# One block for output projection with routing, experts and per-layer embedding, with the next stage's weights loaded and split early

## The edit

The last three stages share one block, with one set of kept tiles and semaphores. Waits on single semaphores stand where the barriers stood. Every block is opened with `no_gpsimd_drain=True`. `experts` loads its first expert's weights once the last output product is done (`mm_ok`), and splits its first six pieces before it waits for the rows. `embed` loads its weights once weight slot 0 is free, the projections of its first four tiles are made before the first tile's large product, and in the steady loop the projection runs three tiles ahead. The bodies of the stages lose one level of indentation; the diff is shown without regard to that, and cut.

```diff
-    def __init__(self, nc, stack, stage):
+    def __init__(self, nc, stack, stage, owner=None):
         self.nc, self.stack, self.stage, self.sems, self.held = nc, stack, stage, [], None
-
+        if owner is None:
         stack.callback(self.clear)
+        else:
+            self.sems = owner.sems
...
-        with nc.Block() as block:
+        with nc.Block(no_gpsimd_drain=True) as block:
...
                 steps(sp, step)
-                for v in range(NS):
-                    sp.wait_ge(h_out[v], NT // NS * 16)
-                    sp.wait_ge(n_out[v], NT // NS * 16)
...
-                    link(q, dve.tensor_tensor(dest[:], spot[:], total[:], ALU.add))
+                dve.tensor_tensor(dest[:], spot[:], total[:], ALU.add).then_inc(plan_ok, 1)
...
+            sp.wait_ge(mm_ok, NT)
                 load(0, 0)
+            sp.wait_ge(rows_in, 16)
                 load(1, 1)
+            sp.wait_ge(plan_ok, 1)
...
                 pool.wait_ge(scattered, 2 * NT * 16)
+            pool.wait_ge(plan_ok, 1)
                 pool.indirect_dma_start(rows_b[:], None, row_tok.rearrange("(r p) o -> r (p o)", p=P),
...
+            act.wait_ge(mm_ok, NT)
+            for n in range(RING):
+                high(0, n, 0, 16)
                 take_x(0, 0)
-                slot, have = which(0)
-                for n in range(8):
-                    high(0, n, slot, have)
+            for n in range(RING, 8):
+                high(0, n, 0, 16)
+            act.wait_ge(plan_ok, 1)
...
+            dve.wait_ge(keep.h_out[0], NT // 4 * 16)
+            for n in range(RING):
+                low(0, n, 0)
+            dve.wait_ge(rows_in, 16)
+            dve.tensor_copy(rows_f[:], rows_b[:]).then_inc(rows_f_ok, 1)
...
-                load(0, 0)
-                load(1, 1)
-                for k in range(NW):
...
+            for t in range(NS):
+                load_p(t, t)
+            end = sp.value_load(plan[0:1, 2 * NB + NE - 2:2 * NB + NE - 1], min_val=1, max_val=NB + 1)
+            at.hold(sp, y_ps, end)
+            for i in range(NW // 2):
+                src = ple_gate[(i - 1) * 2 * P:i * 2 * P] if i else ple_proj
+                sp.dma_start(wraw[:, 2 * i:2 * i + 2], src.rearrange("(k p) n -> p k n", p=P)).then_inc(w_in[i], 16)
+            for v in range(4):
+                sp.wait_ge(keep.h_out[v], NT // 4 * 16)
+            sp.wait_ge(wl_ok, ALL)
+            for t in range(3):
+                load_h(t, t)
...
+            for b in range(2):
+                pool.wait_ge(y_out[b], (NB + 1 - b) // 2 * 16)
...
                 act.wait_ge(eps_set, 1)
-                for k in range(NW):
-                    split_w(k)
-                    if k == 0:
-                        front(0, 0)
+            split_w(0)
+            split_w(1)
+            take_p(0, 0)
+            act.wait_ge(y_ps, NB + 1)
+            act.wait_ge(y_out[(NB - 1) % 2], (NB - 1) // 2 * 16)
+            act.activation(keep.y[:, (NB - 1) % 2], keep.psY[:].rearrange("p a n -> p (a n)"), ACT.Copy).then_inc(y_ok, 1)
+            for t in range(EARLY):
+                if t + 1 < EARLY:
+                    take_p(t + 1, t + 1)
+                stats(t, t)
+                split_w(KP + 2 * t)
+                split_w(KP + 2 * t + 1)
+            take_h(0, 0)
                 steps(act, step)
...
+            for t in range(EARLY):
+                if t + 1 < EARLY:
+                    split_p(t + 1, t + 1)
+                scale(t, t)
+                split_w(KP + 2 * t)
+                split_w(KP + 2 * t + 1)
                 add(0, 0)
                 index(2, 2)
+            split_h(0, 0)
                         add(1, 1)
                         index(3, 3)
-                dve.wait_ge(gain_in, 16)
                 steps(dve, step)
...
+            def gate(t, u):
                             pe.wait_ge(alo_ok, t * 2 + 2)
                         if later(t):
+                    pe.wait_ge(sg_ok, t)
+                else:
+                    pe.wait_ge(ple_ok, EARLY)
+                    pe.wait_ge(wlo_ok, NW)
+                for k in range(KD):
+                    last = three(psG, ahi, alo, u % 2, k, KP + k, k == 0, k == KD - 1)
+                last.then_inc(g_ps, 1)
...
+            def step(t, u):
+                if inside(t + 1):
+                    turn_h(t + 1, u + 1)
+                if later(t) and inside(t + 3):
+                    project(t + 3, u + 3)
+                gate(t, u)
+                if inside(t + 4):
+                    turn_p(t + 4, u + 4)
...
-                front(0, 0)
+            turn_p(0, 0)
+            for t in range(EARLY):
+                if t + 1 < EARLY:
+                    turn_p(t + 1, t + 1)
+                project(t, t)
+            turn_h(0, 0)
                 steps(pe, step)
...
+        with nc.Block(no_gpsimd_drain=True) as block:
+            project_out(nc, block, keep, mix, x, a["w_out"][0], a["ffn_norm"], a["w_router"], ident, a["below"], a["upper"],
+                        a["bases"], a["parts"], a["tokens"], h1, xn_rows, row_tok)
+            experts(nc, block, keep, xn_rows, row_tok, a["w_gate"], a["w_up"], a["w_down"], y_rows)
+            embed(nc, block, keep, h1, y_rows, a["p"].rearrange("a b s d -> (a b s) d"), a["ple_proj"][0], a["ple_norm"],
+                  a["ple_gate"][0], out.rearrange("a s d -> (a s) d"))
```

More of the change, by code:

```diff
@@ new lines, in _, with split_w, front, take_xT @@
+        @block.scalar
+        def _(act):
+            act.preload_act_table_set("natural_log_exp_and_others")
+            def split_w(k):
+                act.wait_ge(w_in[k % NS], 16 * (k // NS + 1))
+                act.activation(whi[:, k], wraw[:, k % NS], ACT.Copy).then_inc(whi_ok, 1)
+            def front(t, u):
+                b = u % 2
+                if later(t, 2):
+                    act.wait_ge(mm_ok, t - 1)
+                for i in range(2):
+                    act.wait_ge(mT_ps, t * 2 + i + 1)
+                    act.activation(mhi[:, b, i * 4:(i + 1) * 4], psT[i][:], ACT.Copy).then_inc(mhi_ok, 1)
+            def take_xT(t):
+                if later(t):
+                    act.wait_ge(lg_ps, t)
+                for i in range(2):
+                    act.wait_ge(xT_ps, t * 2 + i + 1)
+                    act.activation(xT[:, i * 4:(i + 1) * 4], psR[i][:], ACT.Copy).then_inc(xT_ok, 1)
+            def exponentials(q):
+                act.wait_ge(top_ok, q + 1)
+                act.activation(aff[:], tmp[:], ACT.Exp).then_inc(exp_ok, 1)
+            def step(t, u, q):
+                b, v = u % 2, u % NS
+                if inside(t + 1):
+                    front(t + 1, u + 1)
+                if u == 1 and later(t, 4):
+                    exponentials(q)
+                if later(t):
+                    take_xT(t - 1)
+                act.wait_ge(h_ok, t + 1)
+                if later(t):
+                    act.wait_ge(sq_ok, t)
+                if later(t, 2):
+                    act.wait_ge(xn_ok, t - 1)
+                act.activation(sq[:], h[:, v], ACT.Square, accum_out=ss[:, b:b + 1]).then_inc(sq_ok, 1)
+                act.wait_ge(sq_ok, t + 1)
+                act.activation(lnm[:, b:b + 1], ss[:, b:b + 1], ACT.Ln, bias=eps[:], scale=1.0 / D).then_inc(lnm_ok, 1)
+                act.wait_ge(lnm_ok, t + 1)
+                act.activation(rs[:, b:b + 1], lnm[:, b:b + 1], ACT.Exp, scale=-0.5).then_inc(rs_ok, 1)
+            act.wait_ge(eps_set, 1)
+            front(0, 0)
+            for k in range(KD):
+                split_w(k)
+            steps(act, step)
+            take_xT(NT - 1)
+            exponentials(NQ - 1)
@@ new lines, in _, with load @@
+        @block.sync
+        def _(sp):
+            def load(e, slot):
+                if later(e, 2):
+                    end = sp.value_load(plan[0:1, bass.ds(e + (2 * NB - 2), 1)], min_val=1, max_val=NB + 1)
+                    at.hold(sp, s["y_ps"], end)
+                for i, (src, w_in, kn) in enumerate(((w_gate, wg_in, KD), (w_up, wu_in, KD), (w_down, wd_in, KF))):
+                    if later(e):
+                        at.hold(sp, w_in, e * 16)
+                    sp.dma_start(w3[:, slot, i].rearrange("p (k n) -> p k n", k=kn),
+                                 src[0, bass.ds(e, 1)].rearrange("a (k p) n -> p (a k) n", p=P)).then_inc(w_in, 16)
+            sp.wait_ge(mm_ok, NT)
+            load(0, 0)
+            sp.wait_ge(rows_in, 16)
+            load(1, 1)
+            sp.wait_ge(plan_ok, 1)
+            with sp.Fori(1, NE // 2) as pair:
+                load(pair * 2, 0)
+                load(pair * 2 + 1, 1)
@@ new lines, in _, with high, which, take_x @@
+        @block.scalar
+        def _(act):
+            def high(t, n, slot, have):
+                if n in (0, 4, 8):
+                    act.wait_ge((wg_in, wu_in, wd_in)[n // 4], have)
+                if later(piece(t, n), RING):
+                    act.wait_ge(w_used, piece(t, n) - RING + 1)
```

(196 more changed lines are left out.)

1249 lines of the change are left out of this document (509 added, 740 removed).

## The computation

```python
def grouped_moe(xn, w_router, w_gate, w_up, w_down):
    aff = jax.nn.softmax(xt @ w_router, axis=-1)              # 16 experts in 4 groups
    g_sel = jnp.argmax(lax.top_k(aff_g, TOP_K)[0].sum(-1), axis=-1)
    top_w, top_local = lax.top_k(in_group, TOP_K)             # the two best of that group
    ...
    order = jnp.argsort(flat_e)                               # rows sorted by expert, padded to blocks of 128
    def expert_block(args):
        xb, e = args
        h = jax.nn.silu(xb @ w_gate[e]) * (xb @ w_up[e])
        return h @ w_down[e]
    ...
h = h + mix @ w_out
h = h + grouped_moe(rms_norm(h, ffn_norm), w_router, w_gate, w_up, w_down)
ple = rms_norm(p @ ple_proj, ple_norm)
h = h + ple * jax.nn.sigmoid(h @ ple_gate)
```

## Where the time went without the edit

| | |
|---|---|
| median of three executions | 3012.8 us |
| the profiled execution | 3002.54 us, span 3000.9 us |
| TensorE matmul busy | 2544.9 us (85%) |
| VectorE busy | 1973.6 us (66%) |
| ScalarE busy | 1677.5 us (56%) |
| GpSimd busy | 747.3 us (25%) |
| TensorE 1795 to 1875 us (end of `project_out`, start of `experts`) | 6.66 us busy, granted clock 0.50 |
| TensorE 1950 to 2010 us (inside `experts`) | 60.00 us busy; VectorE 56.28, ScalarE 48.97 |
| TensorE 2717 to 2763 us (end of `experts`, start of `embed`) | 13.49 us busy, granted clock 0.59 |

### One profiled run, no edit

The page is one execution under the profiler, slowest core; times in us unless marked ns, Lnnn a source line. Parts: engine busy times, 40 slices in busy tenths (PEclk is TensorE's granted clock), DMA queues, the critical chain, the costliest instruction groups (busy, mean ns, idle before and its releaser), DMA issues. The chain is left out here.

```text
span 3000.9 us, 43074 instructions
## 1 busy us (share of the span) xinstructions
PE 2544.9 (85%) x13057; PEld 2138.5 (71%) x13057; DVE 1973.6 (66%) x2691; ACT 1677.5 (56%) x2809; POOL 747.3 (25%) x656
## 2 busy tenths in 40 slices
PE   5999999994666378778879990999999999995998
PEld 4878788783566357667668880788888888884887
DVE  2332332326999598989852431999999999994443
ACT  5433433223555377667742220888888888883554
POOL 0111101114878254645520111000000000001332
PEclk9999999996888699999989995999999999997999
DMA  4443443423222410100043752363664666114442
GB/s 162 154 172 145 154 162 135 162 81 107 90 84 77 127 32 12 36 8 11 12 160 141 140 85 102 135 226 140 227 219 155 224 225 230 63 43 183 150 149 87
DMA packets 196181, 375.52 MB, mean 125 GB/s; under 512 B 15018, under 2 KB 83898, under 8 KB 196064
## 3 DMA queue, kind: packets, MB, share of 16 engines
q1 hardware_dynamic: 165152, 270.06, 27.6%
q0 software_dynamic: 30912, 104.03, 9.6%
HBM read 282.12 MB, written 91.92 MB: 125 GB/s over the span
## 5 line engine op out<-in xcount | busy, mean ns | idle before, releaser
L1111 POOL TENSOR_SCALAR att_pr<-att_pr,att_coef 128x512 f32<-128x512 f32 (+3 forms) x160 | 232.8, 1470 | 231.1 <-DVE att_coef L1301 142.6
L406 PE MATMUL in_psM<-in_whi,in_hhi 128*128 128x512 f32 x640 | 253.5, 396 | 17.9 <-DVE in_hlo L313 17.9
L406 PE MATMUL in_psM<-in_wlo,in_hhi 128*128 128x512 f32 x640 | 252.4, 394 | 0.0
L406 PE MATMUL in_psM<-in_whi,in_hlo 128*128 128x512 f32 x640 | 252.3, 394 | 0.0
L319 DVE TENSOR_TENSOR in_wlo<-in_wraw,in_whi 128x4096 fp32r<-128x4096 f32 (+1 forms) x32 | 124.5, 3892 | 188.7 <-ACT in_whi L251 188.7
L1163 ACT ACTIVATE att_pr<-att_psS,att_nm 128x512 f32<-128x512 f32 (+3 forms) x320 | 196.4, 620 | 89.7 <-DVE att_nm L1278 87.4
L2127 DVE TENSOR_TENSOR moe_wl<-moe_wd,moe_wh 128x1024 fp32r<-128x1024 f32 x188 | 217.6, 1219 | 41.7 <-ACT moe_wh L2058 41.7
L2127 DVE TENSOR_TENSOR moe_wl<-moe_wg,moe_wh 128x1024 fp32r<-128x1024 f32 x188 | 220.7, 1214 | 1.4 <-ACT moe_wh L2058 1.3
L2127 DVE TENSOR_TENSOR moe_wl<-moe_wu,moe_wh 128x1024 fp32r<-128x1024 f32 x188 | 220.7, 1214 | 0.1
L1406 PE MATMUL att_psS<-att_khi,att_qs 128*128 128x512 f32 (+3 forms) x320 | 143.0, 447 | 74.9 <-ACT att_pr L1163 71.8
L2058 ACT ACTIVATE moe_wh<-moe_wd 128x1024 fp32r x188 | 183.6, 1048 | 37.7 <-PE moe_psU L2205 35.6
(11 more groups left out here) (312 smaller groups left out, 7180.3 us busy)
## 6 DMA issues: line engine op xcount, KB each, us to landing
in_wraw<-w_in SPq DMA_DIRECT2D x24, 2048.0 KB, 8.9
moe_wg<-w_gate SPq DMA_DIRECT2D x16, 2048.0 KB, 10.8
moe_wu<-w_up SPq DMA_DIRECT2D x16, 2048.0 KB, 15.7
moe_wd<-w_down SPq DMA_DIRECT2D x16, 2048.0 KB, 21.4
y_rows<-moe_y POOLq DMA_DIRECT2D x47, 512.0 KB, 4.5
tok<-in_st POOLq DMA_DIRECT2D x80, 256.0 KB, 2.3
in_xs<-x SPq DMA_DIRECT2D x16, 512.0 KB, 9.2
in_wraw<-w_in SPq DMA_DIRECT2D x8, 1024.0 KB, 5.2
```

What stands on the lines that cost most here:

```text
L406: last = pe.matmul(out, l, r, start=(k == 0 and i == 0), stop=(k == KD - 1 and i == 2))
L1111: pool.tensor_scalar(pr1[:, i % 3, cut], pr1[:, i % 3, cut], coef[:, i % 2, 1, j:j + 1], None, ALU.mult).then_inc(scaled, 1)
```

## A guess before measuring

With TensorE busy without a break inside the last three stages, only handovers could gain: 35 (routing to experts) + 9 (experts to embedding) + 4 (first two handovers) = 48 us, so 3012.8 - 48 = 2965 us, range 2948 to 2989.

## On the chip

Change in run time: +0.43%.

The kernel became slower. The changed kernel took 3022.64 us (median of five, 3016.62 to 3025.14), the kernel before 3010.14 us (five, 3004.35 to 3018.16) beside it: a ratio of 1.0043, with a 95% interval of 1.0026 to 1.0060. The profiled executions have spans of 3015.0 and 3000.9 us.

The account below looks back on a forecast made before the run.

Parts of the forecast that it names:

- Some 28 us of the gap are drain and barrier, and go.: Routing to experts: scatters land 5 to 8 us after issue, so some 28 us are block-end drain and barrier, and go.
- GpSimd itself is busy with its scatters in the silent gap; then it takes 2990.: Routing to experts, likeliest shortfall: GpSimd's scatters fill the gap, 28 us stay, kernel takes 2990 us; no separate chance given.
- The wait for the weight split goes.: Table read to first expert product, 23.4 us: its last piece, 2.7 us after the rows' split, goes; six pieces are ready.
- The next waits on weights, 4 us, go.: After the handover to experts: the next waits on weights, 4 us, go, counted within that handover's 35 us.
- From experts to embedding ScalarE becomes the limit; the first large (gate) product starts at about 2760.: Experts to embedding: statistics and weight splits fill ScalarE from 2721 to 2750 us; first gate product about 2760, before 2760.9.
- Three small products are done ahead, 9 us.: Experts to embedding: three small products already done, each a fifth of a tile's 14.7 us, gain 9 us in all.
- The first two handovers lose their drains, 4 us.: First two handovers: they lose their drains, 11 us against 4 us for a lighter one; 4 us taken as gain.
- The way to a slower kernel: Expert blocks: moved tiles and earlier loads lengthen each of 47 by 1.2 us, giving 3020 us; slower had chance 0.03.

## Afterwards

### Why the prediction was wrong

The kernel was forecast at 2965 us, 48 us faster; it became 12.5 us slower, 3022.6 against 3010.1 us. **The main cause of the measured slowdown is the new order of the embedding's loop**, which lets TensorE wait 17.2 us where it waited for nothing before. With the order mended (p loaded before h, and the large product and its sigmoid put before the small product and its statistics), and all else of the change kept, the kernel took 3001.1 us against 3006.2. **The expected gain was absent because the gap between routing and experts is the time that the scatters themselves take**, and the change leaves them as they are: with 24 scatters in place of 32 the changed kernel took 2990.4 us against 2999.4, and its expert stage began 30 us earlier. With both it took 2971.4 us against 2999.4.

- *"Some 28 us of the gap are drain and barrier, and go."* Wrong, and the largest term. The prediction said that the scatters (indirect DMAs that write the tokens' numbers into the table) land 5 to 8 us after their issue. That figure of the trace belongs to the other DMAs of the same table; the scatters' own group shows no time to landing. With the drain left out of the kernel before and nothing else changed, the barrier was passed 1.8 us after the last issue, the table was still read after a wait of 37 us, and the time stayed (ratio 1.0003). The drain and the scatters ran side by side, and taking away one of two waits that end together gives nothing. In the changed kernel the table was read 41.3 us after the last scatter's issue, against 37.1 us before. The silence in the windows of the kernel before, no DMA packet for 31 us, looked like proof that the scatters were over; it was not.
- *"GpSimd itself is busy with its scatters in the silent gap; then it takes 2990."* This rival was right in that the time belongs to the scatters; that GpSimd itself is what works on them is not shown. It was named as the likeliest shortfall, yet not given its weight: a bracket that says "issue" for 36 us names nothing that the profile can see, and is no evidence for a drain.
- *"The wait for the weight split goes."* Right: after the change the first expert product waits 1.4 us for the rows' split and not for the weights', and comes 3.4 us after the rows are turned instead of 6.0. It is overlaid by a table that is read late. From the last large product of the output projection to the reading of the table the changed kernel takes 5.6 us more (72.8 against 67.2 us). From there to the first expert product it takes 6.5 us less (16.9 against 23.4 us): 2.6 us are the weight split, and the table lands after 3.8 us instead of 8.3. What remains is 0.9 us.
- *"The next waits on weights, 4 us, go."* Not gained. Behind the first product the expert stage of the kernel before has one wait of TensorE for split weights, 3.8 us, late in the stage; after the change it is 3.9 us.
- *"From experts to embedding ScalarE becomes the limit; the first large (gate) product starts at about 2760."* Right: it starts at 2759.0 us, and the three pieces it was made of are in the trace: four times 4.2 us of statistics, the weight splits (ScalarE is done with both at 2747.2 us), two tiles added by VectorE.
- *"Three small products are done ahead, 9 us."* Mis-sized, and overrun. With the order mended the loop over the tiles is 3.9 us shorter than before, not 9: 1.2 us go to its first large product, which now runs in part at a lower granted clock (0.72 instead of 1.00 in its first 4 us), 2.0 us are waits that stay, and the rest is not accounted for. As the change stands the loop is 15.7 us longer. The prediction looked at what leaves the loop and not at the order of what stays: it took the 14.7 us of a tile for granted. Two things in the new order break it. The load of p stands behind a load that is issued only 5.6 us after a store, when that store has landed, and p is now used 3.3 us after its issue instead of two tiles later. Exchanging the two loads took out the whole wait of 10.1 us, but only 0.12% of the time (ratio 1.0031 against 1.0043, with intervals that overlap), and 5.4 us of the loop, since the second fault then shows in all 12 tiles. And the small product stands close behind the split of p, which ScalarE makes only after the sigmoid of the large product: 11.9 us in 12 tiles. With the large product moved between the split and its use that wait is gone as well. The waits that the trace names do not add up to the whole loss, as 0.8 us of wait make a tile 1.0 us longer.
- *"The first two handovers lose their drains, 4 us."* Not shown. The last large product of the output projection starts 2.1 us earlier in the changed kernel, but from execution to execution it moves by more: in six traces with the same code up to there it starts between 1784.4 and 1789.9 us, and in two of the old code at 1786.8 and 1792.6 us.
- *The way to a slower kernel* was sought in the 47 expert blocks. They take 1.3 us more in all, from first to last product (842.5 against 841.2 us); the loss was in the stage behind.

The Trainium skill, in "Perfetto Trace Analysis", "Summary: the profiler window per engine type", says that for a DMA issued by GpSimd the profile's interval is the making of the descriptors, and that the movement of data is hidden from it. The trace agrees: most of the scatters' rows last 0.96 us each, while the last sixteen take 65.3 us until their semaphore has them, 4.1 us each.

What stays open is where in a scatter the 4 us go. GpSimd's rows, 0.96 us every 1.26 us, do not hold them. Weights that were loaded beside the scatters crawled: in the changed kernel they came at 250 GB/s from 1793 to 1803 us, at 72 GB/s to 1818 us and at 47 GB/s to 1852 us, with the DMA engines' share at 1.03 to 1.04 all the while; in the kernel before without its drain they came at 39 GB/s until the table was read, and at 349 GB/s behind it. When nothing else ran, the share was 0.00 for the last 27 us of the same wait. So the scatters hold back other transfers, but in a way that their own packets in the trace do not show. Whether 128 single writes of four bytes each are what makes one slow was not tried.

### What to carry to other kernels

Before a wait is taken for a drain, a barrier or an idle engine, look for what else ends at the same moment: leave out only that one thing and see whether the next instruction comes earlier. A bracket without a releaser and a window without packets are gaps in the view, not proof of free time.

When a loop is rearranged to run a product further ahead, follow every operand of it through each engine's order again: how long after its issue is a load used, what stands ahead of it in its queue, and what lies between a split and the product that reads it. Three small products taken out of this loop were worth less than one wait of a microsecond or two put into each of its turns.

### What the runs showed of the hardware that was not expected

- Indirect scatters of 128 rows of one int32 are issued every 1.26 us and complete at 4.1 to 4.3 us each when weights are loaded beside them (34.3 us for the last eight, 65.3 us for the last sixteen), at 3.8 us each when the loads start only after the last issue (60.7 us for sixteen), and at 3.5 us each when nothing else is moved (56.0 us for sixteen, from 1797.33 to 1853.34 us).
- Weight loads of 2 MB beside them land late: the second and third of the changed kernel after 62.5 and 68.9 us, against 14.5 and 21.6 us in the kernel before, where they ran after the scatters. Loading them early did no harm on balance: the kernel that loads them only after the scatters had a ratio of 1.0070 against 1.0043, with intervals that just overlap.
- Other traffic stays slow long after the scatters' issue: in the kernel before 26 to 37 GB/s at a DMA share of 1.14 to 1.22 from 1682 to 1700 us, behind eight scatters issued from 1673 to 1682 us.
